# One 4 KB room moved from raw weights to the high parts of weights, in a transformer layer on eight cores

### Which function is being tuned?

```python
h = rms_norm(x, ln_mix_g)
q, k, v, u, gate_logits = split(h @ w_in)            # q, k: 8 heads x 2 x 64; v: 8 heads x 128
o = diff_attention(q, k, v, rel_bias_table, lam)     # softmax(q1 k1) - lam * softmax(q2 k2), chunk-causal
o = rms_norm(o, subln_g, SUBLN_EPS) * (1 - lambda_init)
y_attn = o @ w_proj_attn
y_pool = multiscale_pool(u, w_pool_grp, pool_scale) @ w_proj_pool   # windows of 2, 4, 8, 16
g_attn, g_pool = split(sigmoid(gate_logits))
x = x + (g_attn * y_attn + g_pool * y_pool) @ w_out
h = rms_norm(x, ln_mlp_g)
x = x + square(relu(h @ w_mlp_up)) @ w_mlp_down
return rms_norm(x, ln_final_g)
```

### What does the change do?

The rooms of the first set are divided otherwise: 8 for raw numbers and low parts, 7 for high parts, instead of 9 and 6. The sum of the memory is the same, and so are the plan and the instructions; the assignment of units to rooms, and with it what each load and each split waits for, is worked out anew by `slots`.

```diff
 UNIT = 1024
-RAW_SLOTS = 9
-HI_SLOTS = 6
+RAW_SLOTS = 8
+HI_SLOTS = 7
```

### What did one profiled run look like?

One profiled execution on the slowest core, in us unless ns is written; L12 is line 12 of the kernel. 1 busy time (PEld: TensorE's weight loads), 2 busy tenths in 40 slices (PEclk: granted clock), 3 DMA queues, 4 the chain that ended last, 5 costly groups with the idle time before them and its releaser, 6 DMA issues.

```text
span 419.3 us, 6231 instructions; the slowest of 8 cores (416.7 to 419.3 us)
## 1 busy us (share of the span) xinstructions
PE 401.5 (96%) x2416; PEld 352.0 (84%) x2416; DVE 301.4 (72%) x417; ACT 255.9 (61%) x369; POOL 3.0 (1%) x11
## 2 busy tenths in 40 slices
PE   2999999999999999999999999999999999999994
PEld 1888888978989898988989989999998878888883
DVE  2568898898777545434555367699997889967983
ACT  3575772784737333332335184699766899787762
POOL 1000001000000000000000000000000000000000
PEclk9999999999999999999999999999999999999998
DMA  6999756691817112201404761499999999999951
GB/s 182 315 335 338 265 142 211 211 295 62 217 46 192 71 52 63 62 0 52 111 2 123 233 207 52 136 298 325 338 335 316 318 344 336 343 286 288 343 208 51
DMA packets 25869, 84.96 MB, mean 203 GB/s; under 512 B 3408, under 2 KB 5072, under 8 KB 25840
## 3 DMA queue, kind: packets, MB, share of 16 engines
q1 hardware_dynamic: 25568, 84.45, 63.4%
q0 software_dynamic: 128, 0.10, 0.1%
q10 hardware_dynamic: 144, 0.01, 0.0%
HBM read 83.98 MB, written 0.57 MB: 202 GB/s over the span
## 4 chain that ended last, share of the span: by engine, by line
PE 80%; DVE 11%; ACT 4%; issue 2%; DMA 1%; ACTq 0%; DVEq 0%
PE lin_ps L1184 21%; PE lin_ps L1173 11%; PE s_ps L1290 9%; PE lin_ps L1210 8%; PE s_ps L1114 5%; PE lin_ps L1267 5%; DVE w_lo L850 4%; PE s_ps L1267 4%; PE s_ps L1231 3%; PE lin_ps L1114 3%; PE tp_ps L1254 2%; PE s_ps L1080 1%; PE tp_ps L1114 1%; PE s_ps L1282 1%; PE tp_ps L1124 1%
## 5 line engine op out<-in xcount | busy, mean ns | idle before, releaser
L850 DVE TENSOR_TENSOR w_lo<-w_raw,w_hi 128x1024 fp32r<-128x1024 f32 (+1 forms) x74 | 87.8, 1213 | 27.0 <-ACT w_hi L703 26.6
L703 ACT ACTIVATE w_hi<-w_raw 128x1024 fp32r<-128x1024 f32 (+1 forms) x74 | 75.3, 1049 | 14.1 <-PE lin_ps L1184 6.7
L1184 PE MATMUL lin_ps<-h_lo,w_hi 128*128 128x512 f32 x128 | 50.8, 397 | 0.0
L1184 PE MATMUL lin_ps<-h_hi,w_lo 128*128 128x512 f32 x128 | 49.9, 390 | 0.0
L1184 PE MATMUL lin_ps<-h_hi,w_hi 128*128 128x512 f32 x128 | 49.9, 390 | 0.0
L1173 PE MATMUL lin_ps<-w_lo,h_hi 128*128 128x256 f32 x128 | 37.0, 289 | 0.0
L1173 PE MATMUL lin_ps<-w_hi,h_hi 128*128 128x256 f32 x128 | 36.2, 283 | 0.0
L1173 PE MATMUL lin_ps<-w_hi,h_lo 128*128 128x256 f32 x128 | 36.2, 283 | 0.0
L765 ACT ACTIVATE k_hi<-k_raw 128x512 fp32r<-128x512 f32 x16 | 10.1, 631 | 35.2 <-DVE k_raw L945 35.2
L1184 PEld LDWEIGHTS lin_ps<-h_lo,w_hi 128*128 128x128 f32 x128 | 24.0, 188 | 6.5 <-issue 1.4
L1184 PEld LDWEIGHTS lin_ps<-h_hi,w_lo 128*128 128x128 f32 x128 | 24.0, 188 | 5.1
(11 more groups left out here) (331 smaller groups left out, 1021.5 us busy)
## 6 DMA issues: line engine op xcount, KB each, us to landing
w_raw<-in_weights SPq DMA_DIRECT2D x78, 512.0 KB, 6.7
w_raw_val<-in_weights SPq DMA_DIRECT2D x16, 512.0 KB, 17.6
w_raw_map<-in_weights SPq DMA_DIRECT2D x13, 512.0 KB, 18.5
w_raw_own<-in_weights SPq DMA_DIRECT2D x9, 512.0 KB, 19.5
x_tok<-in_x SPq DMA_DIRECT2D x8, 512.0 KB, 18.9
x_raw<-in_x_t SPq DMA_DIRECT2D x7, 512.0 KB, 13.3
w_raw_end<-in_weights SPq DMA_DIRECT2D x6, 512.0 KB, 19.2
scale_bc<-in_weights SPq DMA_DIRECT2D x3, 512.0 KB, 18.6
```

The costliest lines, as they stand in the source:

```text
L703: act.activation(unit(u, 0)[:, c], raw_unit(u)[:, c], ACT.Copy).then_inc(w_hi_ready, 1)
L850: dve.tensor_tensor(unit(u, 1)[:, c], raw_unit(u)[:, c], f32(unit(u, 0))[:, c], ALU.subtract).then_inc(w_lo_ready, 1)
L1184: ins = pe.matmul(lin_bank(item), unit(units[0], w)[:, cols(k, P)], h_t[x][:, k, cols(half, HALF)], start=(k, w, x) == (0, 0, 1), stop=(k, ...
```

### What were the times without the change?

| what | value |
|---|---|
| time, median of 3 runs | 423.59 us (421.86 to 426.62) |
| the profiled execution: own time, span of its slowest core | 421.12 us, 419.3 us |
| spans of the eight cores | 416.7 to 419.3 us |
| TensorE, VectorE, ScalarE busy | 401.5 us (96%), 301.4 us (72%), 255.9 us (61%) |
| chain of waits, by engine | PE 80%, DVE 11%, ACT 4%, issue 2%, DMA 1% |
| high parts, line 703 (the group's 74 splits from w_raw) | 75.3 us busy, 1,049 ns each |
| low parts, line 850 (74 of them, in w_lo) | 87.8 us busy, 1,213 ns each |
| loads of a unit into w_raw, issue to landing, median | 6.7 us |
| granted clock of TensorE, mean over a core's span | 0.995 to 0.998 |

### What was predicted before the run?

The prediction took TensorE, busy 401.52 us of a 419.3 us span, to bound the kernel almost from end to end. It summed 423.6 - 0.8 (gain) + 1.2 (cost) = 424.0 us, between 421.0 and 428.0.

### What happened to the run time?

The kernel now needs 3.1% more time.

| | before | with the change |
|---|---|---|
| time, median | 422.74 us (4 runs) | 436.96 us (4 runs, 433.48 to 478.12) |
| ratio, 95% interval | | 1.0311 (1.0273 to 1.0348) |
| the profiled execution: own time, span of its slowest core | 421.12, 419.3 us | 436.88, 435.1 us |
| spans of the eight cores | 416.7 to 419.3 us | 420.9 to 435.1 us |
| TensorE busy | 401.5 us | 406.3 us |

The change costs 3.1%, some 13 us, and it makes the cores unequal: with the same instructions one core needs 421 us and another 435 us.

What follows compares the result with a forecast made beforehand.

Steps and rivals of the forecast that it cites:

- No more than 3.6 us to gain, 0.5 to 1 us likely.: TensorE's idle time between its first and last stretches: about 3.6 us caps the gain, with 0.5 to 1 us expected.
- ScalarE's waits for TensorE, 8.2 us in sum: Splits of weights: they waited for TensorE 8.2 us in three places, given as the sign that high rooms were scarcer.
- Rooms for high parts are the scarcer kind.: Splits of weights: they waited 8.2 us for TensorE but only 3.4 us for loads, so high rooms are scarcer.
- The 3.4 us of waiting for loads: Splits of weights: they waited for their loads only 3.4 us in five places, against 8.2 us for TensorE.
- 1.6 us a unit at the full DMA engines, 290 to 330 us.: Stretch at 327 GB/s: one unit less held at its start can bring each later split 1.6 us later.
- The cost of the lost room, "1 to 1.5 us in all": Full DMA stretch and first loads at head 0's keys: later splits and loads cost 1 to 1.5 us, some hidden.
- one more wait at the keys of head 0: First loads: the ninth unit, held until 74.15 us, must free its room before the seventeenth, shortly before splits at 81 us.
- 430 us as its worst outcome: Burst after 74 us: an exposed load holds up ScalarE's in-order evictions, 430 us; slower by over 1% got 0.19.
- one exposed load of 6.7 us: Burst after 74 us, worst case: the later room exposes a whole load of 6.7 us, the median of the table.
- The first 8.1 us of idle time: First 20 us: TensorE idles 8.1 us before any weight is split, subtracted when working out the possible gain.

### Why was the prediction wrong?

Units of weights are counted from 0 here, and "full-clock cores" are those with a mean granted clock above 0.96.

The main cause of the 13 us: with eight raw rooms the load of unit 16 must wait until TensorE is done with the keys of head 0. It leaves at 72.92 us, not 61.41 us. Its own split comes in time, but the queue of loads is in order, so the mask and bias loads wait behind it and then stand in the middle of a burst of weight loads. The weight loads behind them are issued more slowly (2.87 us for one issue, not 0.33 us) and land later: unit 18 landed 14.2 us after the end of the keys, 8.4 us before the change. ScalarE runs a fixed order in which the split of this unit comes ahead of an eviction that TensorE needs, so TensorE stands still for 5.5 us there and for 6.6 us at the same pattern around the keys of head 1 (there a load landed 11.5 us after its issue; 5.7 us before), and then runs at half its clock for a while: 11.7 us more idle and 4.7 us more busy time on the slowest core. With the raw room taken away and no high room added, full-clock cores took 426.7 us on average, as with the change (427.4 us; before, 418.0 to 418.5 us). With the mask and bias loads moved ahead of the wait they took 420.1 us. In the kernel before, with only these loads moved behind the wait, they took 420.6 us: it takes both, the lost room and the small loads behind it.

- **"No more than 3.6 us to gain, 0.5 to 1 us likely."** The bound held, the gain didn't come. The seventh high room removed ScalarE's waits for TensorE, 8.2 us in sum, but with eight raw rooms that gave nothing: 8 and 6 rooms took 426.7 us, 8 and 7 took 427.4 us. Nine raw rooms with seven high rooms were not run.
- **"Rooms for high parts are the scarcer kind."** This read a sum of waits over the whole span. Just after the keys the loads came barely in time before the change: unit 18 landed at about 82.5 us, and the last of the three splits done in one go from 81.18 to 84.14 us is its own, which leaves some 0.6 us (an estimate, with a third of 2.96 us for a split). The 3.4 us of waiting for loads said nothing of how near that was.
- **"1.6 us a unit at the full DMA engines, 290 to 330 us."** This did not happen: TensorE was idle 1.9 us there, 2.2 us before.
- **The cost of the lost room, "1 to 1.5 us in all", is the step that failed.** It was made of the transfer time of one unit and of one more wait at the keys of head 0, part of it hidden. It had no term for what stands in the queue behind that wait, none for a second place, and none for the clock. For the room alone it was not far off: with the small loads out of the way it cost 2.1 us (420.1 against 418.0 us), though unit 16 left just as late. With them behind the wait it cost 8.9 us in the mean of the cores and 15.8 us on the slowest. The prediction even named this place, gave 430 us as its worst outcome and took it to be the unlikely case.
- **The size of the worst case.** It counted one exposed load of 6.7 us. There are two late loads, of 8.6 and 11.5 us, since the plan has the same pattern again at the keys of head 1, and the clock came on top.
- **A reading.** The first 8.1 us of idle time are not quite "before any weight is split": the first half unit is split in them, from 6.57 us on. The sum does not change by it.

Of the loads the Trainium skill says (DMA: Bandwidth & Descriptors, "Anatomy of one DMA") that the DMA engines do not wait on semaphores, and that any wait is on the issuing sequencer before dispatch. The queue rows agree: nothing was issued between 60.59 and 72.92 us, the mask included, though before the mask left at 68.79 us. The same page of the Trainium skill ("Specifications") asks for 512 bytes or more in a transfer for full rate; 149 of the 982 packets between 110 and 128 us were smaller. The longer landing agrees with it, but no run here parts the size of the packets from the bytes and the order; over the whole kernel the number of such packets is the same before and after, 3,408, so it is their place that changed.

Left open: why a load behind the small ones takes so long to issue, and why cores with the same instructions differ. In the profiled execution with the change the loads issued between 104 and 120 us took at most 6.3 us on core 1 and 11.6 us on core 2, and their spans are 420.9 and 435.1 us; which cores are slow changes from one execution to the next. Moving the splits of units 16 and 17 as well was not tried.

### What carries over to other kernels?

A ring of rooms one shorter makes each load wait for the unit one place further on. A late release alone may cost little: here a load that left some 11 us later cost 2.1 us. Write down, for each load near a long-held unit, which release it waits for before and after; then see what else stands in that queue behind the wait, and what in-order work on the engine that consumes the load stands ahead of something the bottleneck needs. A sum of waits near zero shows that a buffer was deep enough, not that it had a room to spare.

### What did the runs show of the hardware?

- A stall of TensorE costs more than its length. It was idle from about 83 to 88 us with the granted clock still at 1.00, then ran at 0.50 until about 94 us; idle from about 120 to 126 us, it was at 0.50 from 122 until past 130 us. The two stalls gave 4.7 us of extra busy time to 11.7 us of extra idle time. The Trainium skill (TensorE: Matmul & The Clock Gate, "Part 1: The HAM clock gate") puts it so: "the default state is throttled, and activity releases the throttle"; the trace agrees, with 1.2 GHz behind both stalls.
- A weight load issued behind the mask and bias loads kept SyncE's queue busy for up to 2.5 to 3.6 us, by core, and landed up to 7.8 to 11.3 us after its issue. With the small loads sooner an issue took 335 ns at most, and the slowest landing was 5.9 to 7.9 us, by core.
- Effects of late loads do not add up: 2.1 us for the room alone, 2.4 us for the place of the small loads alone, 8.9 us for both. What counts is which split is late: with nine raw rooms the late one at the second place was behind the eviction that TensorE needed, and there 5.38 us of waiting by ScalarE cost TensorE 1.7 us at most, later on.
